# Stick-breaking attention: the later key blocks summed on GpSimd, and one TensorE product per sum

## The chip, the core and the metric

The kernel runs on one core of one Trainium2 chip. The metric is the device time of one execution in microseconds (us), the median of the runs shown. The engines have these names: PE (TensorE, with PEld for its weight loads), ACT (ScalarE), DVE (VectorE), POOL (GpSimd) and SP (SyncE, which issues DMAs). Each runs its own queue of instructions in order, and they synchronise by semaphores.

## The reference, cut to what matters

The reference is two layers of a model on 512 tokens of width 1024: a mixed state-space and attention block, then a block with a convolution, two gated feed-forward networks and one stick-breaking attention with 16 heads of width 64. The change is in the stick-breaking attention alone:

```python
z = einsum('bhqd,bhkd->bhqk', qblk, kh) * scale
mask = ts[None, :] < tq[:, None]                       # strictly earlier keys
log_1m = where(mask, log_sigmoid(-z), 0.0)
rev = lax.cumsum(log_1m, axis=3, reverse=True)         # over the keys, from the last
log_a = log_sigmoid(z) + (rev - log_1m)
a = where(mask, exp(log_a), 0.0)
out = einsum('bhqk,bhkd->bhqd', a, vh)
```

With s = softplus(z) = -log_sigmoid(-z), log_a is z minus the sum of s over this key and all later keys that the query may see. So each key block needs its own sums within the block (a triangle of ones) and the sums of all later blocks.

## The kernel before

The attention works head by head, keys on the 128 partitions and queries along the free axis. The 512 keys are four blocks kc = 0 to 3 of 128. For block kc only queries from kc*128 on count, so the four regions of one head hold 512, 384, 256 and 128 queries: 1280 columns (`SBC`), in three PSUM banks that `sb_bank(h)` gives, in turn for even and odd heads. `SB_OFF` says where each region starts: block 0 at 0, block 1 at 512, block 3 at 896, block 2 at 1024. `SB_PARTS` cuts the 1280 columns into two parts, first the 768 columns of blocks 1, 3 and 2, then the 512 columns of block 0.

One head h passes these stages:

- PE, `zs(h)`: the logits z into PSUM, with the mask added (L1126, L1129, L1132).
- ACT, `soft(h)`: `EX` = exp(z), all 1280 columns in one instruction (L1706), then log(1 + x) in two parts (L1709).
- DVE, for each part: the softplus made safe for large z, s = max(min(EX, 20), z) (L2524, one operand in SBUF, one in PSUM), announced by `sp_ready`; then a copy rounded to the matmul format, `EXH` (L2527, `sp_hi`). After both parts the remainders `EXL` = s - EXH, also in two parts (L2532, `sp_lo`; both operands in SBUF).
- PE, `tri(h)`: adds minus the sums to z in PSUM. It makes one pass with `EXH` and one with `EXL`. A pass has 9 products: `TRIR[:, 0:P]`, a triangle of -1, on each block's own columns (two of the blocks share one product, L1147), and a broadcast column of -1 for every pair of a block and a later block (L1155). They stream 2560 columns a pass. `tri_done` counts two steps a head: blocks 1 to 3 done, and all done.
- ACT, `weights(h)`: `AW` = exp of the result, in two parts (L1728, `a_ready`).
- PE, `sb_values`: the products with V, for two heads together (L1167): 4 instructions after odd steps, 12 after even ones.
- ACT copies the outputs of two heads (`sb_out_hi`, L1733, `SYH`), and DVE forms their remainders (L2537, `SYL`).

The order on PE is written out by hand: step i does `zs(i)`, `tri(i-1)`, then `sb_values` of two heads earlier (L1174 and after). ACT does `soft(i)`, `weights(i-1)`, outputs. `zs(i)` writes into the PSUM banks that `weights(i-2)` reads, so it waits for `a_ready`; at heads 2 and 3, where there are no values yet, four idle products (L1018) fill the place. In this whole stretch POOL has nothing to do: it waits in `ln_lo("wo", ...)` for the layer norm that comes after the attention. Everywhere else most of the time is three-product matmuls with split weights (L598 to L600).

Elsewhere in the kernel POOL does subtractions of the same kind as those of the change: `ln_lo` (L460) and `weight_lo` (L466), beside DVE's own `split_lo` (L1776, both operands in SBUF).

Of the kernel before, what the change touches and what calls it, by code (L numbers as in the profile page):

```python
# [24 lines left out]
F32 = mybir.dt.float32  # L25
# [6 lines left out]
P = 128  # L32
# [124 lines left out]
def build(nc, w, w_ada, w_gate, c_row, w_small, w_ple, p_t, x_t, par, out):  # L157
    with ExitStack() as ctx:
# [73 lines left out]
        EXL = [at(f"EXL{i}", 36 + 5 * i, [P, SBC], F32R) for i in range(2)]  # L232

# [70 lines left out]
        def rows(t, i, n):  # L304
# [22 lines left out]
        dt_ps, dt_u, ut_ps, dt_e, dt_w, dt_l, da_ready, cs_ps, dt_x, dt_d = (sem(s) for s in (  # L327
            "dt_ps", "dt_u", "ut_ps", "dt_e", "dt_w", "dt_l", "da_ready", "cs_ps", "dt_x", "dt_d"))
# [16 lines left out]
        cst_ready, csp_ps, csx_hi, csx_lo = sem("cst_ready"), sem("csp_ps"), sem("csx_hi"), sem("csx_lo")  # L345
# [6 lines left out]
        tok_free = sem("tok_free")  # L352
        tri_done, a_ready, sb_pv = (sem(s) for s in ("tri_done", "a_ready", "sb_pv"))
# [72 lines left out]
        def _(pool):  # L426
# [102 lines left out]
            for stage in ("pw2", "down0", "wo"):  # L529
                ln_lo(stage, L, X, H)  # L530

# [10 lines left out]
        def _(sp):  # L542
# [40 lines left out]
            sp.wait_ge(sp_lo, 2)  # L583
            loads(SLOT0["wo"] + 1, NSLOTS)
# [9 lines left out]
        def _(pe):  # L594
# [194 lines left out]
            def step_rows():  # L789
                pe.wait_ge(dt_u, 1)  # L790
                for c in range(NT):
                    mm = nc.tensor.transpose(PS[:, 5, c * SMALL:(c + 1) * SMALL], SU[0:SMALL, c * P:(c + 1) * P],
                                             IDENT[0:SMALL, 0:SMALL])
                mm.then_inc(ut_ps, 1)

            def running_sums():
# [6 lines left out]
                for n in range(1, NT):  # L803
# [3 lines left out]
                                 skip_group_check=True).then_inc(cs_ps, 1)  # L807
# [7 lines left out]
            mm.then_inc(csp_ps, 1)  # L815
# [323 lines left out]
            def tri(h):  # L1139

                if h == 0:
                    pe.wait_ge(tri_ready, 1)
                flat = sb_bank(h)

                for ex, ready in ((EXH[h % 2] if h else EXHS, sp_hi), (EXL[h % 2], sp_lo)):
                    pe.wait_ge(ready, 2 * h + 1)
                    nc.tensor.matmul(flat[:, T:2 * T], TRIR[:, 0:P], ex[:, T:2 * T], start=False, stop=True,  # L1147
                                     skip_group_check=True)
                    for kc, jc in ((2, 2), (1, 2), (1, 3), (2, 3), (0, 0), (0, 1), (0, 2), (0, 3)):
                        if (kc, jc) == (0, 0):  # L1150
                            pe.wait_ge(ready, 2 * h + 2)
                        o = SB_OFF[kc] + (jc - kc) * P
                        w = T - jc * P
                        lhs = TRIR[:, 0:P] if kc == jc else TRIR[:, P:P + 1].to_broadcast([P, P])
                        mm = nc.tensor.matmul(flat[:, o:o + w], lhs, ex[:, SB_OFF[jc]:SB_OFF[jc] + w],  # L1155
                                              start=False, stop=True, skip_group_check=True)
                        if ready is sp_lo and (kc, jc) in ((2, 3), (0, 3)):
                            mm.then_inc(tri_done, 1)
# [30 lines left out]
        def _(act):  # L1189
# [114 lines left out]
            act.wait_ge(csp_ps, 1)  # L1304
# [396 lines left out]
            def soft(i):  # L1701
                ex = EX[i % 2] if i else EXS
                act.wait_ge(sz_ps, i + 1)
                if i >= 2:
                    act.wait_ge(sp_lo, 2 * i - 2)
                own.did(a(ex[:], sb_bank(i)[:, 0:SBC], ACT.Exp))  # L1706
                own.settle()
                for cc in SB_PARTS:
                    a(ex[:, cc], ex[:, cc], ACT.Ln, bias=1.0).then_inc(sz_exp, 1)  # L1709
# [57 lines left out]
        def _(dve):  # L1767
# [120 lines left out]
            dve.wait_ge(ut_ps, 1)  # L1888
# [29 lines left out]
            dve.wait_ge(cs_ps, 1)  # L1918
# [711 lines left out]
```

## Time and profile before

| what | value |
|---|---|
| median of 3 runs | 1950.04 us (1949.91 to 1950.57) |
| the profiled execution | 1948.45 us |
| its span, first to last instruction | 1946.7 us |
| busy: PE, DVE, ACT, POOL | 1896.1, 1062.5, 749.7, 175.0 us |
| share of PE in the chain that ended last | 93% |
| mean granted TensorE clock | 0.993 of full speed |

The span is what the trace covers; about 1.8 us of the execution lie around it. Busy times count instructions only, not waits. The chain that ended last follows the last instruction back to whatever released each step. The stick-breaking stretch runs from about 1361 us (first `zs`) to about 1467 us (the first product of the output projection).

### The profile page before, as it was taken

To read this page: it belongs to the slowest core of one execution; us is meant where nothing else is said; L and a number is where in the kernel's file an instruction comes from. 1 tells how busy PE (TensorE), PEld (TensorE's weight loads), DVE (VectorE), ACT (ScalarE), POOL (GpSimd) and SP (SyncE) were. 2 spreads that over 40 slices of the span, in tenths; PEclk is the share of its full clock that TensorE was granted. 3 is DMA by queue.
4 is the path that set the end of the run, shared out by engine and by line. 5 is a ranking of instruction groups with operands and counts; after the bars stand their busy time and mean duration, and the time that the engine had idled before them with its cause. 6 is when DMAs were issued, how large, how long until landed. Compare 5 with 4: busy or idle time off the path is not lost.

```text
span 1946.7 us, 23086 instructions
## 1 busy us (share of the span) xinstructions
PE 1896.1 (97%) x9211; PEld 1526.2 (78%) x9211; DVE 1062.5 (55%) x1279; ACT 749.7 (39%) x993; POOL 175.0 (9%) x123
## 2 busy tenths in 40 slices
PE   6999999999999998999999999999999999999997
PEld 4767788877788765888888888888778888888886
DVE  6874342246535878845555533542686645555434
ACT  5433332244323546442222322543673523232223
POOL 5500000000000445110000000200000200000001
PEclk9999999999999999999999999999999999999998
DMA  9211232211132444122323233222102222323321
GB/s 400 88 66 50 84 105 91 103 64 45 65 108 87 132 132 142 65 87 87 107 86 108 87 108 108 86 88 87 44 1 98 77 97 86 108 86 104 112 89 63
DMA packets 31053, 186.46 MB, mean 96 GB/s; under 512 B 3329, under 2 KB 5505, under 8 KB 10498
## 3 DMA queue, kind: packets, MB, share of 16 engines
q1 hardware_dynamic: 29392, 175.96, 26.8%
q10 hardware_dynamic: 1586, 9.44, 1.2%
q8 instruction: 54, 0.88, 0.2%
q14 instruction: 21, 0.17, 0.0%
HBM read 174.64 MB, written 2.10 MB: 91 GB/s over the span
## 4 chain that ended last, share of the span: by engine, by line
PE 93%; DVE 2%; ACT 2%; issue 1%; POOL 1%; DMA 0%; ACTq 0%; SPq 0%; POOLq 0%; DVEq 0%
PE PS L598 26%; PE PS L600 26%; PE PS L599 26%; PE PS L1155 2%; PE PS L668 1%; PE PS L667 1%; PE PS L666 1%; PE PS L1036 1%; PE PS L960 1%; PE PS L1167 1%; PE PS L979 1%; PE PS L1126 1%; PE PS L1129 1%; ACT WH L1202 1%; PE PS L923 1%
## 5 line engine op out<-in xcount | busy, mean ns | idle before, releaser
L598 PE MATMUL PS<-H,WH 128*128 128x512 f32 (+1 forms) x1616 | 623.4, 386 | 18.7 <-POOL L L497 8.4
L600 PE MATMUL PS<-H,WL 128*128 128x512 f32 (+1 forms) x1616 | 617.0, 382 | 0.0
L599 PE MATMUL PS<-L,WH 128*128 128x512 f32 (+1 forms) x1616 | 616.5, 382 | 0.0
L1776 DVE TENSOR_TENSOR WL<-RAW,WH 128x2048 fp32r<-128x2048 f32 x135 | 313.4, 2322 | 268.3 <-ACT WH L1202 264.0
L598 PEld LDWEIGHTS PS<-H,WH 128*128 128x128 f32 x1616 | 304.9, 189 | 90.0 <-issue 12.6
L1202 ACT ACTIVATE WH<-RAW 128x2048 fp32r<-128x2048 f32 x141 | 269.0, 1909 | 221.2 <-PE PS L600 183.3
L600 PEld LDWEIGHTS PS<-H,WL 128*128 128x128 f32 x1616 | 304.7, 189 | 58.5
L599 PEld LDWEIGHTS PS<-L,WH 128*128 128x128 f32 x1616 | 305.0, 189 | 56.6 <-issue 0.2
L460 POOL TENSOR_TENSOR L<-X,H 128x512 fp32r<-128x512 f32 x32 | 48.9, 1539 | 1273.7 <-ACT H L1580 720.8
L1648 ACT ACTIVATE TT<-TT 128x512 f32<-128x512 f32 x44 | 27.8, 632 | 310.4 <-DVE TT L2469 310.4
L598 PE MATMUL PS<-FH,WH 128*128 128x512 f32 (+1 forms) x376 | 142.8, 380 | 0.0
L600 PE MATMUL PS<-FH,WL 128*128 128x512 f32 (+1 forms) x376 | 141.2, 375 | 0.0
L599 PE MATMUL PS<-FL,WH 128*128 128x512 f32 (+1 forms) x376 | 141.2, 375 | 0.0
L2465 DVE TENSOR_SCALAR TT<-PS,PAR 128x512 f32<-128x512 f32 x44 | 35.6, 810 | 92.6 <-PE PS L600 92.6
L598 PEld LDWEIGHTS PS<-FH,WH 128*128 128x128 f32 x376 | 70.8, 188 | 13.8 <-issue 1.0
L599 PEld LDWEIGHTS PS<-FL,WH 128*128 128x128 f32 x376 | 70.7, 188 | 13.6 <-issue 1.0
L600 PEld LDWEIGHTS PS<-FH,WL 128*128 128x128 f32 x376 | 70.7, 188 | 12.9
L1352 ACT ACTIVATE TT<-PS,PAR 128x512 f32<-128x512 f32 x24 | 16.5, 688 | 149.5 <-PE PS L600 149.5
L2469 DVE SCALAR_TENSOR_TENSOR TT<-PS,PAR,TT 128x511 f32<-128x511 f32 x88 | 65.9, 749 | 12.5 <-DVE TT L2465 6.1
L598 PE MATMUL PS<-YH,WH 128*128 128x512 f32 (+1 forms) x160 | 57.3, 358 | 7.5 <-POOL YL L460 7.5
L2235 DVE SCALAR_TENSOR_TENSOR PS<-HC,PAR,PS 128x512 f32<-128x512 f32 x92 | 62.5, 749 | 0.0
L599 PE MATMUL PS<-YL,WH 128*128 128x512 f32 (+1 forms) x160 | 56.2, 351 | 0.0
(365 smaller groups left out, 2489.0 us busy)
## 6 DMA issues: line engine op xcount, KB each, us to landing
RAW<-w SPq DMA_DIRECT2D x148, 1024.0 KB, 5.0
HS<-HC SPq DMA_DIRECT2D x32, 264.0 KB, 5.0
ADA<-w_ada ACTq DMA_DIRECT2D x4, 1024.0 KB, 23.7
ADA<-w_ada SPq DMA_DIRECT2D x4, 1024.0 KB, 23.1
GA<-w_gate SPq DMA_DIRECT2D x1, 4096.0 KB, 19.8
PWR<-w_ple ACTq DMA_DIRECT2D x2, 1024.0 KB, 4.9
out<-X SPq DMA_DIRECT2D x8, 256.0 KB, 2.1
X<-x_t SPq DMA_DIRECT2D x2, 512.0 KB, 6.4
```

What stands on the lines that cost most here:

```text
L460: nc.gpsimd.tensor_tensor(pair(lo, p, cols(h)), pair(src, p, cols(h)), pair(hi, p, cols(h)).bitcast(F32), ALU.subtract).then_inc(ln_ready, 1)
L598: nc.tensor.matmul(ps, wh, xh, start=start, stop=False, skip_group_check=skip)
L599: nc.tensor.matmul(ps, wh, xl, start=False, stop=False, skip_group_check=skip)
L600: return nc.tensor.matmul(ps, wl, xh, start=False, stop=stop, skip_group_check=skip)
L666: nc.tensor.matmul(ps, H[:, k, cc], wh, start=k == 0, stop=False)
L1155: mm = nc.tensor.matmul(flat[:, o:o + w], lhs, ex[:, SB_OFF[jc]:SB_OFF[jc] + w], start=False, stop=True, skip_group_check=True)
L1202: a(WH[:, p], RAW[:, p], ACT.Copy).then_inc(w_hi, 1)
L1648: a(TT[:, p, :], TT[:, 3, :], ACT.Silu).then_inc(sl_ready, 1)
L1776: v.tensor_tensor(WL[:, p], RAW[:, p], WH[:, p].bitcast(F32), ALU.subtract).then_inc(w_lo, 1)
L2235: own.did(v.scalar_tensor_tensor(cv if n == taps - 2 else dst, src, w_, dst, ALU.mult, ALU.add))
L2465: own.did(v.tensor_scalar(c, gate_ps, w_, dcol("fconv_b", s.val(1, layer * FC)), ALU.mult, ALU.add))
L2469: ins = v.scalar_tensor_tensor(c[:, :, d:T], gate_ps[:, :, 0:T - d], w_, c[:, :, d:T], ALU.mult, ALU.add)
```

## The change

POOL gets a loop over the heads. Once the first part of s is there (`sp_ready`), it forms three sums of 128 queries each in `SUM`: blocks 1 and 2 for query block 2, blocks 2 and 3 for query block 3, and with block 1 added again for query block 3. It rounds them to `SUMH` (`su_hi`) and forms the remainders `SUML` (`su_lo`). `tri` then takes 8 products of 2048 columns a pass in place of 9 of 2560: the products of a block with several later blocks are replaced by one product with their sum. PE waits for `su_hi` or `su_lo` ahead of the first product that uses a sum, in the middle of each pass. The buffers lie in the weight buffers `WH` and `WL` of a slot that is free during the attention. POOL's `ln_lo("wo")` now stands behind the loop, SP waits for `su_hi` ahead of the next weight load into the same half, ACT's `soft` waits for `su_hi` of two heads earlier, and four early semaphores are merged into one to make room.

```diff
+        SUB = 8 * ((SLOT0["wo"] + 1) % 2)
+        SUM = [at(f"SUM{i}", 64 + SUB + 2 * i, [P, 3, P]) for i in range(2)]
+        SUMH = [at(f"SUMH{i}", 68 + SUB + 2 * i, [P, 3, P], F32R) for i in range(2)]
+        SUML = [at(f"SUML{i}", 80 + SUB + 2 * i, [P, 3, P], F32R) for i in range(2)]
...
-            for stage in ("pw2", "down0", "wo"):
+            for stage in ("pw2", "down0"):
                 ln_lo(stage, L, X, H)
+
+            pool.wait_ge(slot_done, SLOT0["v1"] + COUNT["v1"])
+            for h in range(SB_HEADS):
+                ex, su = EX[h % 2] if h else EXS, SUM[h % 2]
+                firsts = ex[:, SB_OFF[1] + P:SB_OFF[2] + P].rearrange("p (n t) -> p n t", n=2)[:, :, 0:P]
+                seconds = ex[:, SB_OFF[2]:SB_OFF[2] + 2 * P].rearrange("p (n t) -> p n t", n=2)
+                pool.wait_ge(sp_ready, 2 * h + 1)
+                if h >= 2:
+                    pool.wait_ge(tri_done, 2 * (h - 1))
+                own.did(nc.gpsimd.tensor_tensor(su[:, 0:3:2, :], firsts, seconds, ALU.add))
+                own.settle()
+                own.did(nc.gpsimd.tensor_tensor(su[:, 1, :], ex[:, SB_OFF[1] + 2 * P:SB_OFF[3]], su[:, 2, :], ALU.add))
+                own.settle()
+                nc.gpsimd.tensor_copy(SUMH[h % 2][:], su[:]).then_inc(su_hi, 1)
+                pool.wait_ge(su_hi, h + 1)
+                nc.gpsimd.tensor_tensor(SUML[h % 2][:], su[:], SUMH[h % 2][:].bitcast(F32),
+                                        ALU.subtract).then_inc(su_lo, 1)
+            ln_lo("wo", L, X, H)
...
             sp.wait_ge(sp_lo, 2)
+            sp.wait_ge(su_hi, 1)
             loads(SLOT0["wo"] + 1, NSLOTS)
...
-                for ex, ready in ((EXH[h % 2] if h else EXHS, sp_hi), (EXL[h % 2], sp_lo)):
+                ones = TRIR[:, P:P + 1].to_broadcast([P, P])
+
+                def add(lhs, o, x):
+                    n = x.shape[-1]
+                    return nc.tensor.matmul(flat[:, o:o + n], lhs, x, start=False, stop=True, skip_group_check=True)
+
+                for ex, su, ready, su_ready in ((EXH[h % 2] if h else EXHS, SUMH[h % 2], sp_hi, su_hi),
+                                                (EXL[h % 2], SUML[h % 2], sp_lo, su_lo)):
+                    sums = su[:].rearrange("p n t -> p (n t)")
                     pe.wait_ge(ready, 2 * h + 1)
-                    nc.tensor.matmul(flat[:, T:2 * T], TRIR[:, 0:P], ex[:, T:2 * T], start=False, stop=True,
-                                     skip_group_check=True)
-                    for kc, jc in ((2, 2), (1, 2), (1, 3), (2, 3), (0, 0), (0, 1), (0, 2), (0, 3)):
-                        if (kc, jc) == (0, 0):
-                            pe.wait_ge(ready, 2 * h + 2)
-                        o = SB_OFF[kc] + (jc - kc) * P
-                        w = T - jc * P
-                        lhs = TRIR[:, 0:P] if kc == jc else TRIR[:, P:P + 1].to_broadcast([P, P])
-                        mm = nc.tensor.matmul(flat[:, o:o + w], lhs, ex[:, SB_OFF[jc]:SB_OFF[jc] + w],
-                                              start=False, stop=True, skip_group_check=True)
-                        if ready is sp_lo and (kc, jc) in ((2, 3), (0, 3)):
-                            mm.then_inc(tri_done, 1)
+                    add(TRIR[:, 0:P], T, ex[:, T:2 * T])
+                    add(TRIR[:, 0:P], SB_OFF[2], ex[:, SB_OFF[2]:SB_OFF[2] + 2 * P])
+                    add(ones, SB_OFF[2] + P, ex[:, SB_OFF[3]:SB_OFF[3] + P])
+                    add(ones, SB_OFF[1] + P, ex[:, SB_OFF[2]:SB_OFF[2] + P])
+                    pe.wait_ge(su_ready, h + 1)
+                    mm = add(ones, SB_OFF[1] + 2 * P, sums[:, 2 * P:3 * P])
+                    if ready is sp_lo:
+                        mm.then_inc(tri_done, 1)
+                    pe.wait_ge(ready, 2 * h + 2)
+                    add(TRIR[:, 0:P], 0, ex[:, 0:T])
+                    add(ones, P, ex[:, SB_OFF[1]:SB_OFF[1] + P])
+                    mm = add(ones, 2 * P, sums[:, 0:2 * P])
+                mm.then_inc(tri_done, 1)
...
                 if i >= 2:
                     act.wait_ge(sp_lo, 2 * i - 2)
+                    act.wait_ge(su_hi, i - 1)
```

The lines left out rename the semaphores `ut_ps`, `cs_ps` and `csp_ps` to further counts of `dt_ps`; PE raises all four in the order in which they are waited for.

## Rows read from the trace of the kernel before

**Rows 1.** Busy time by stretch: stretch, PE, PEld, DVE, ACT, POOL, granted clock, DMA.

```profile
1402.00:1408.00 6.00, 6.00 (x42) 4.57 (x42) 4.44 (x8) 4.22 (x7) 0.00 (x0) 1.00 0.00 0
...
630.00:640.00 10.00, 7.39 (x55) 6.48 (x54) 7.63 (x14) 9.38 (x21) 8.62 (x6) 1.00 0.01 2
```

**Rows 2.** Timeline, one head's way: start, duration, engine, line, operation, count, [idle before].

```profile
1404.29 1.24 ACT L1706 ACTIVATE EX<-PS 128x1280 f32<-128x1280 f32 x1 [1.75 <-PE PS L1132]
...
1406.51 0.95 DVE L2524 SCALAR_TENSOR_TENSOR EX<-EX,PS 128x768 f32<-128x768 f32 x1 [1.49 <-ACT EX L1709]
...
1406.83 1.52 PE L1167 MATMUL PS<-AW,VTOK 128*64 128x384 f32 x12
1406.83 1.28 ACT L1728 ACTIVATE AW<-PS 128x768 f32<-128x768 f32 x2
...
1407.50 0.56 DVE L2527 CAST EXH<-EX 128x768 fp32r<-128x768 f32 x1
...
1408.28 0.91 PE L1126 MATMUL PS<-QL,KS 64*128 64x384 f32 x4
...
1408.69 0.43 DVE L2527 CAST EXH<-EX 128x512 fp32r<-128x512 f32 x1
1409.03 1.55 DVE L2532 TENSOR_TENSOR EXL<-EX,EXH 128x768 fp32r<-128x768 f32 x2
...
1410.29 1.24 ACT L1706 ACTIVATE EX<-PS 128x1280 f32<-128x1280 f32 x1 [0.69 <-PE PS L1132]
```

**Rows 3.** Timeline of PE, end of one EXL pass, cut into short stretches.

```profile
1400.41 0.56 PE L1155 MATMUL PS<-EXL,TRIR 128*128 128x128 f32 x2
...
1400.81 0.34 PE L1155 MATMUL PS<-EXL,TRIR 128*128 128x384 f32 x1
...
1400.99 0.34 PE L1155 MATMUL PS<-EXL,TRIR 128*128 128x256 f32 x2
...
1401.26 1.08 PE L1167 MATMUL PS<-AW,VTOK 128*64 128x512 f32 x4
```

**Rows 4.** Timeline: exponentials of heads 3 and 15, and the values after head 15.

```profile
1387.16 1.24 ACT L1706 ACTIVATE EX<-PS 128x1280 f32<-128x1280 f32 x1 [1.71 <-PE PS L1132]
...
1456.56 1.24 ACT L1706 ACTIVATE EX<-PS 128x1280 f32<-128x1280 f32 x1 [0.69 <-PE PS L1132]
...
1463.76 3.67 PE L1167 MATMUL PS<-AW,VTOK 128*64 128x384 f32 x28
```

**Rows 5.** POOL's groups over the whole span: line, operation, count | busy us, mean ns.

```profile
L466 POOL TENSOR_TENSOR WL<-RAW,WH 128x2048 fp32r<-128x2048 f32 x9 | 41.5, 4610 | 57.1 <-ACT WH L1202 57.1
...
L514 POOL TENSOR_SCALAR_AFFINE_SELECT I<-I 128x32 f32<-128x32 f32 x2 | 0.4, 213 | 0.1
...
L444 POOL TENSOR_SCALAR_AFFINE_SELECT IDENT<-IDENT 128x128 f32<-128x128 f32 x1 | 0.3, 292 | 0.2 <-POOL COLS L440 0.2
```

**Rows 6.** DVE's remainder groups in 1355 to 1480 us, each shape apart.

```profile
L2532 DVE TENSOR_TENSOR EXL<-EX,EXH 128x768 fp32r<-128x768 f32 x15 | 14.3, 951 | 0.0
...
L2532 DVE TENSOR_TENSOR EXL<-EX,EXH 128x512 fp32r<-128x512 f32 x15 | 10.3, 684 | 0.0
```

**Rows 7.** Timeline, DVE where POOL works beside it.

```profile
1526.64 0.68 DVE L2251 TENSOR_TENSOR X<-X,PS 128x512 f32<-128x512 f32 x1
...
1527.96 1.22 DVE L2444 CAST WH<-RAW 128x2048 fp32r<-128x2048 f32 x1
...
1529.22 3.27 DVE L1776 TENSOR_TENSOR WL<-RAW,WH 128x2048 fp32r<-128x2048 f32 x1
```

**Rows 8.** Timeline of POOL in the same stretch, cut into short stretches.

```profile
1526.77 1.29 POOL L460 TENSOR_TENSOR L<-X,H 128x512 fp32r<-128x512 f32 x1 [0.35 <-ACT H L1580]
...
1528.42 1.91 POOL L460 TENSOR_TENSOR L<-X,H 128x512 fp32r<-128x512 f32 x1 [0.36 <-ACT H L1580]
...
1530.30 3.35 POOL L460 TENSOR_TENSOR L<-X,H 128x512 fp32r<-128x512 f32 x1
```

**Rows 9.** Line L1776 over the whole span, from the page's costliest groups.

```profile
L1776 DVE TENSOR_TENSOR WL<-RAW,WH 128x2048 fp32r<-128x2048 f32 x135 | 313.4, 2322 | 268.3 <-ACT WH L1202 264.0
```

More of the change, by code:

```diff
@@ L326, in build @@
         xc_ready = sem("xc_ready")
-        dt_ps, dt_u, ut_ps, dt_e, dt_w, dt_l, da_ready, cs_ps, dt_x, dt_d = (sem(s) for s in (
-            "dt_ps", "dt_u", "ut_ps", "dt_e", "dt_w", "dt_l", "da_ready", "cs_ps", "dt_x", "dt_d"))
+        dt_ps, dt_u, dt_e, dt_w, dt_l, da_ready, dt_x, dt_d = (sem(s) for s in (
+            "dt_ps", "dt_u", "dt_e", "dt_w", "dt_l", "da_ready", "dt_x", "dt_d"))
         tok_ready, bt_ps, bt_ready, cb_ps, cb_ready = (sem(s) for s in (
@@ L344, in build @@
         sele_ready = sem("sele_ready")
-        cst_ready, csp_ps, csx_hi, csx_lo = sem("cst_ready"), sem("csp_ps"), sem("csx_hi"), sem("csx_lo")
+        cst_ready, csx_hi, csx_lo = sem("cst_ready"), sem("csx_hi"), sem("csx_lo")
         ple_in, ple_hi, ple_lo, pg_ready, pg_used = (sem(s) for s in (
@@ L352, in build @@
         tok_free = sem("tok_free")
+        su_hi, su_lo = sem("su_hi"), sem("su_lo")
         tri_done, a_ready, sb_pv = (sem(s) for s in ("tri_done", "a_ready", "sb_pv"))
@@ L793, in step_rows @@
                                              IDENT[0:SMALL, 0:SMALL])
-                mm.then_inc(ut_ps, 1)
+                mm.then_inc(dt_ps, 1)
             def running_sums():
@@ L806, in running_sums @@
                 nc.tensor.matmul(total, ones, DA[:, :, 0:SSM_HEADS], start=False, stop=True,
-                                 skip_group_check=True).then_inc(cs_ps, 1)
+                                 skip_group_check=True).then_inc(dt_ps, 1)
             slot(Step(2), "xbc", (hl, hl), midway=step_rows)
@@ L814, in _ @@
                 mm = nc.tensor.transpose(PS[0:64, 7, c * P:(c + 1) * P], CST[:, c, :], IDENT[:])
-            mm.then_inc(csp_ps, 1)
+            mm.then_inc(dt_ps, 1)
             def xt(i):
@@ L1303, in _ @@
             split_hi(Step(0), 1, 6)
-            act.wait_ge(csp_ps, 1)
+            act.wait_ge(dt_ps, 4)
             a(CSX[0:64], PS[0:64, 7, :], ACT.Copy).then_inc(csx_hi, 1)
@@ L1886, in _ @@
             split_lo(Step(0), 1, 4)
-            dve.wait_ge(ut_ps, 1)
+            dve.wait_ge(dt_ps, 2)
             own.did(v.tensor_copy(UT[:], PS[:, 5, 0:SMALL * NT].rearrange("p (c h) -> p c h", c=NT)))
@@ L1916, in _ @@
             split_lo(Step(0), 1, 5)
-            dve.wait_ge(cs_ps, 1)
+            dve.wait_ge(dt_ps, 3)
             sums = PS[:, 6, 0:24 * NT].rearrange("p (c h) -> p c h", c=NT)
```

## The prediction

> **What bounds the kernel now.** I read the busy time by stretch first, then the timeline of the stick-breaking stretch, then every place in the trace where POOL and DVE work at once. In the attention PE is busy 6.00 of 6.00 us at full granted clock, while POOL has 0.00 [rows 1]. So a shorter PE step is worth something there, and POOL is free. The reader should see in the timeline how one head hangs together [rows 2]. I count from E, the start of a head's exponential on ACT (1404.29). ACT needs two instructions before DVE can form the safe softplus of the first part, whose end I call R: 1406.51 + 0.95 = 1407.46, which is E + 3.17. DVE then rounds part one (starts R + 0.04), forms part two, rounds it (R + 1.23) and makes both remainders (R + 1.57 to R + 3.12). On PE a step with 12 value instructions takes 1.45 us for them (1406.83 to 1408.28), and from the start of `zs` to the next exponential 2.01 us (1408.28 to 1410.29). Heads 3 and 15 lie 69.40 us apart [rows 4], so two heads, a pair, take 69.40 / 6 = 11.57 us. After head 15 nothing overlaps any more: its values begin 1463.76 - 1456.56 = 7.20 us after its E [rows 4].
>
> **What it removes.** Each pass of `tri` streams 512 columns less. At the full clock that is 512 / 2.4 GHz = 0.21 us; the spacings agree, since the 384-column product that goes takes 0.18 us (1400.81 to 1400.99) and 128 further columns about 0.05 [rows 3]. Two passes and 16 heads make 6.8 us. This is the ceiling, if PE stays the bound.
>
> **What it adds: four POOL instructions a head, in a chain.** POOL subtracts two inputs of 512 columns in 1.29 us [rows 8] and of 2048 in 4.61 [rows 5]: 2.16 ns a column and 0.18 us fixed. So the add of 256 costs 0.74 us, that of 128 costs 0.46, the remainder of 384 costs 1.01. The trace has no POOL copy. Its lower bound is the one-input operation, 0.213 us for 32 columns and 0.292 for 128 [rows 5], which makes 0.50 for 384; its upper bound is the two-input price, 1.01. I take 0.50, as a copy has one input. With some 0.09 us between dependent instructions (an estimate from DVE's gaps of 0.03 to 0.04 [rows 2], which I take larger for POOL), the chain alone would end at R + 0.08 + 0.74 + 0.46 + 0.50 + 1.01 + 3 x 0.09 = R + 3.06.
>
> **But it isn't alone.** Just after R, DVE does the kinds of instructions that stop POOL. The subtraction on POOL that takes 1.29 us beside a DVE instruction with one operand in PSUM [rows 7, 8] (1526.64 and 1526.77) took 1.91 when it began under a DVE cast, and ended 1.15 us after that cast's end at 1529.18. DVE's subtraction of two SBUF operands was queued at 1529.22 and took 3.27 us where its mean is 2.32 [rows 9]: it ended 2.16 us after POOL's end at 1530.33. POOL's next one then took 3.35 and ended 1.16 us after DVE's end at 1532.49. So they take turns: each waits for the other's whole instruction, and one that was already waiting is then about 0.13 us shorter. Between two DVE instructions the waiting POOL one came in first. The Trainium skill has this as a rule (SBUF — State Buffer, section "Who interferes with whom"): DVE in a two-port mode, or with two SBUF inputs, and GpSimd share one port pair, and whichever starts first locks the other out for its whole instruction. The trace agrees (3.35 against 1.29), and the rule speaks against this change; by it the sum is the one below. Had the two shared the port, POOL going on at 1 - (3.35 - 1.29) / 3.27 = 0.37 of its speed, the chain would end at about R + 4.9 and the time come out near 1956.6.
>
> The head's casts (0.56 and 0.43 us [rows 2]) and remainders (0.95 and 0.68 [rows 6]) thus alternate with POOL's four instructions. DVE's first cast holds until R + 0.60. Add 256: to R + 1.21. Second cast: R + 1.23 to 1.66. Add 128, waiting: to R + 2.00. First remainder: to R + 2.82. Copy: to R + 3.19. Second remainder: to R + 3.74. POOL's remainder: to **R + 4.63 = E + 7.80**. Another order moves little, as the same work must pass one after the other: were POOL first at R, its part would end earlier, but DVE's second remainder near R + 4.8, and PE needs that too.
>
> **Where it lands.** PE needs `su_lo` in the middle of the second pass. With 0.08 us to wake it (an estimate, from the same gaps), it goes on at E + 7.88. What is left of the pass is today's 1400.41 to 1401.26 without the 384 columns, 0.85 - 0.18 = 0.67 us [rows 3]: E + 8.55. For odd heads 1.45 us of values and 2.01 until the next exponential in the same PSUM banks follow: 12.01 us for the pair, against 11.57. From head 1 to head 15 these are 7 pairs: 7 x 0.44 = 3.1 us. The first pair has the idle products in the values' place, which I count alike. After head 15 the values begin at E + 8.55 in place of 7.20: 1.35 us more, all of it in the open. The sum is **+4.4 us**. PE's 6.8 us go into its own waits, since behind `su_lo` stand the values, the next `zs` and all of ACT's and DVE's next head. On the profiled execution of 1948.45 us that is 1952.9; the median of the runs is 1.6 above that execution, so I forecast **1954.5**.
>
> **Edits at no cost.** ACT's new wait is for a sum of two heads earlier, done some 5 us before. POOL's own wait for `tri_done` is for two heads earlier too. `ln_lo("wo")` behind the loop has work only when the layer norm comes, about 1525 [rows 8], 60 us later. SP's wait holds its next load until the first head's sums, about a microsecond, for weights first used after the attention. The merged semaphores keep their order. At head 0 POOL begins with the end of the `v1` products, when DVE makes the first remainders; the first `tri` ends perhaps 0.5 us later, but head 3 hangs on head 1, which has that much room. Without these covers each would cost its wait once, under 1 us.
>
> The gaps on PE don't bring its clock down: PE would work 11.57 - 4 x 0.21 = 10.7 of 12.0 us, 89%, and it kept the full clock, 2.4 GHz, where it was busy 7.39 of 10 us [rows 1].
>
> **The rivals.**
> - *The sums come in time (not slower).* POOL's chain ends near R + 3.06, because short instructions don't lock DVE and POOL as the long ones do. Then head 1's loop takes E + 3.17 + 3.06 + 0.08 + 0.67 + 1.45 + 2.01 = 10.44 us, less than other limits. ACT's loop is next: exponential to `AW` 2.54 us (1404.29 to 1406.83), its first 768 of 1280 columns 0.77, waking 0.08, `zs` 2.01 [rows 2]: 5.40. A PE step is 6.00 with 12 values and 5.57 with 4, less 0.43 each: 5.57 and 5.14, so 5.57 + 5.40 = 10.97 for a pair. 7 x -0.60 and -0.2 at the end (6.98 against 7.20) give -4.4 us: 1945.6. Against it: the locked rows above. It decides where the chain ends 4.4 / 8 = 0.55 us earlier than I say, at R + 4.08; below that the change gains.
> - *Nothing measurable.* The chain ends about there, R + 3.9 to 4.3: what pairs lose and gain evens out, 1949 to 1952. For it: shorter POOL instructions than worked out, by a few tenths.
> - *Worse.* DVE keeps the port from the second cast through both remainders, which are queued back to back. Then POOL's last three start at R + 3.12 and end 0.33 + 0.09 + 0.50 + 0.09 + 1.01 later, R + 5.14: 0.51 x 8 = 4.1 us more, 1958.6. A copy at the two-input price gives the same.
>
> **How the numbers follow.** The forecast with its own range, 1952.5 to 1957, has 0.58; the sums in time 0.15; nothing measurable 0.13; worse 0.14. A measurement of this kernel tells about 0.2%, 3.9 us, from no change: the lines are 1946.1 and 1953.9. Of the forecast's 0.58, 0.42 lies above the upper line, and with "worse" that makes 0.56 slower. Of "in time", 0.11 lies beyond the lower line. The rest, 0.33, is the same. The range is 1946 to 1960: it leaves out the lower half of the first rival and the far end of the last, some 0.16 together.
>
> **What would show it.** POOL's 256-column add lasts over 1 us, waiting under the cast, and its 384-column remainder ends 4.4 to 4.9 us after R; DVE's 768-column remainder is longer than 0.95; PE waits for POOL ahead of a sum product in most heads; a pair takes about 12.0 us, and the values begin about 8.5 us after E of head 15. I am wrong if POOL's add takes 0.74 beside the cast, or if PE's waits are for ACT.

## The result and the profile after

The changed kernel takes 1958.5 us (median of 6 runs, 1954.1 to 1959.65); the kernel before, beside it on the same chip, 1949.98 us (6 runs, 1949.6 to 1951.21). The ratio is 1.0037, with a 95% interval of 1.0026 to 1.0047. The change makes the kernel slower by 0.37%, which is more than the 0.2% that can be told from no change. The forecast was 1954.5, with a range of 1946 to 1960. The profiled execution of the changed kernel took 1959.24 us, 10.8 more than the one before it (1948.45).

Where those 10.8 us lie is read first from four marks on the timeline: the exponential of head 1, that of head 15, the first values after head 15, and the first split of a weight behind the attention. In the kernel before they stand at 1376.09, 1456.56, 1463.76 [rows 4] and 1470.46:

```profile
1376.09 1.24 ACT L1706 ACTIVATE EX<-PS 128x1280 f32<-128x1280 f32 x1 [1.31 <-PE PS L1132]
...
1470.46 1.92 ACT L1202 ACTIVATE WH<-RAW 128x2048 fp32r<-128x2048 f32 x1 [1.78 <-DVE SYL L2537]
```

The timeline of the changed kernel, ACT and PE, has them here (start, duration, engine, line, operation, count, idle before):

```profile
1379.61 1.24 ACT L1740 ACTIVATE EX<-PS 128x1280 f32<-128x1280 f32 x1 [1.31 <-PE PS L1156]
...
1463.34 1.24 ACT L1740 ACTIVATE EX<-PS 128x1280 f32<-128x1280 f32 x1 [0.69 <-PE PS L1156]
...
1473.21 3.45 PE L1200 MATMUL PS<-AW,VTOK 128*64 128x384 f32 x14
...
1481.43 1.92 ACT L1235 ACTIVATE WH<-RAW 128x2048 fp32r<-128x2048 f32 x1 [1.78 <-DVE SYL L2571]
```

| stretch | before | after | difference | forecast |
|---|---|---|---|---|
| start to exp of head 1 | 1376.09 | 1379.61 | +3.52 | 0 |
| exp of head 1 to exp of head 15 | 80.47 | 83.73 | +3.26 | +3.1 |
| exp of head 15 to the values after it | 7.20 | 9.87 | +2.67 | +1.35 |
| from those values to the weight split | 6.70 | 8.22 | +1.52 | 0 |

Together that is +10.97. So nothing is added behind the weight split, and three questions are left: the 3.5 us before head 1, where the change only merges semaphores and makes the first head's sums, the loop over the heads, and the end of the attention.

**The loop.** One head of the changed kernel, DVE, POOL and the parts of PE that wait for them, from the timeline. It answers to the head in [rows 2]. The softplus part ends at R = 1399.47 + 0.95 = 1400.42:

```profile
1399.47 0.95 DVE L2558 SCALAR_TENSOR_TENSOR EX<-EX,PS 128x768 f32<-128x768 f32 x1 [1.48 <-ACT EX L1743]
...
1400.46 0.56 DVE L2561 CAST EXH<-EX 128x768 fp32r<-128x768 f32 x1
1400.50 1.10 POOL L545 TENSOR_TENSOR SUM<-EX 128x256 f32<-128x256 f32 x1 [1.62 <-DVE EX L2558]
1400.93 0.68 DVE L2558 SCALAR_TENSOR_TENSOR EX<-EX,PS 128x512 f32<-128x512 f32 x1
...
1401.65 0.43 DVE L2561 CAST EXH<-EX 128x512 fp32r<-128x512 f32 x1
1401.68 0.71 POOL L547 TENSOR_TENSOR SUM<-EX,SUM 128x128 f32<-128x128 f32 x1
...
1401.99 2.13 DVE L2566 TENSOR_TENSOR EXL<-EX,EXH 128x768 fp32r<-128x768 f32 x2
1402.46 1.11 POOL L549 CAST SUMH<-SUM 128x384 fp32r<-128x384 f32 x1
...
1403.65 1.34 POOL L551 TENSOR_TENSOR SUML<-SUM,SUMH 128x384 fp32r<-128x384 f32 x1
...
1405.04 0.33 PE L1173 MATMUL PS<-SUML,TRIR 128*128 128x128 f32 x1
```

The reader should see each POOL row start just inside a DVE row and end 0.3 to 0.9 us after it (the first of the two remainders in the DVE row of 1401.99 ends at 1403.21): POOL's four instructions end at R + 1.18, 1.97, 3.15 and 4.57, where the prediction had 1.21, 2.00, 3.19 and 4.63. DVE's two remainders pay too: 2.13 us for the two, 1.55 before [rows 2]. PE's product with `SUML` starts 0.05 us after POOL's remainder ends.

That head lies where the pairs still settle. In the steady part the chain of the forecast, from an odd head's exponential E = 1415.27 to that of two heads later, reads so (timeline, ACT and PE):

```profile
1415.27 1.24 ACT L1740 ACTIVATE EX<-PS 128x1280 f32<-128x1280 f32 x1 [0.69 <-PE PS L1156]
...
1421.64 0.33 PE L1173 MATMUL PS<-SUMH,TRIR 128*128 128x128 f32 x1 [0.36 <-POOL SUMH L549]
...
1423.06 0.33 PE L1173 MATMUL PS<-SUML,TRIR 128*128 128x128 f32 x1
...
1423.83 0.54 PE L1200 MATMUL PS<-AW,VTOK 128*64 128x384 f32 x2
...
1427.28 1.24 ACT L1740 ACTIVATE EX<-PS 128x1280 f32<-128x1280 f32 x1 [0.68 <-PE PS L1156]
```

PE takes `SUML` at E + 7.79, the values start at E + 8.56, and the pair takes 12.01 us; the forecast had 7.88, 8.55 and 12.01. PE waits for POOL in about every other head: between 1380 and 1464 us seven times for `SUMH`, at most 0.6 us, and seven times the weight load for `SUML`, up to 0.2.

The groups of POOL and DVE in 1360 to 1480 us, each shape apart, say that this is every head (busy us, mean ns):

```profile
L551 POOL TENSOR_TENSOR SUML<-SUM,SUMH 128x384 fp32r<-128x384 f32 x16 | 21.1, 1319 | 1.3
L549 POOL CAST SUMH<-SUM 128x384 fp32r<-128x384 f32 x16 | 17.2, 1076 | 1.0
L545 POOL TENSOR_TENSOR SUM<-EX 128x256 f32<-128x256 f32 x15 | 16.6, 1105 | 22.0 <-DVE EX L2558 22.0
```

```profile
L2566 DVE TENSOR_TENSOR EXL<-EX,EXH 128x768 fp32r<-128x768 f32 x15 | 18.2, 1216 | 0.0
L2566 DVE TENSOR_TENSOR EXL<-EX,EXH 128x512 fp32r<-128x512 f32 x15 | 14.8, 985 | 0.0
```

DVE's rows answer to [rows 6], 951 and 684 ns: each remainder is some 0.27 to 0.30 us longer.

**The end.** Busy time by stretch (stretch, PE, PEld, DVE, ACT, POOL, granted clock, DMA), and PE's rows in head 15's first pass. The first row is the kernel before, in the stretch of its own last head; it was granted its full clock there and in all the stretches below:

```profile
1458.00:1464.00 6.00, 5.62 (x33) 4.04 (x33) 4.17 (x7) 3.07 (x5) 0.00 (x0) 1.00 0.01 3
```

```profile
1464.00:1467.00 3.00, 2.67 (x15) 1.52 (x14) 2.35 (x4) 2.97 (x5) 0.93 (x2) 1.00 0.00 0
1467.00:1470.00 3.00, 1.07 (x6) 0.89 (x6) 2.97 (x5) 0.17 (x1) 2.78 (x4) 0.91 0.00 0
1470.00:1473.00 3.00, 3.00 (x12) 2.69 (x11) 0.20 (x1) 0.58 (x1) 1.06 (x1) 0.50 0.03 5
1473.00:1476.00 3.00, 3.00 (x15) 1.61 (x16) 0.00 (x0) 0.82 (x2) 0.00 (x0) 0.50 0.00 0
1476.00:1479.00 3.00, 3.00 (x21) 1.50 (x18) 1.38 (x2) 1.75 (x3) 0.00 (x0) 0.95 0.00 0
```

```profile
1467.16 0.79 PE L1173 MATMUL PS<-EXH,TRIR 128*128 128x512 f32 x4 [0.50 <-DVE EXH L2561]
...
1469.71 0.47 PE L1173 MATMUL PS<-SUMH,TRIR 128*128 128x128 f32 x1 [1.76 <-POOL SUMH L549]
```

In the loop the scores of the next head stand ahead of these products in PE's queue and fill the time; in the last head there is no next one. So PE waits 0.50 and then 1.76 us in the open, and from shortly before 1470 to shortly after 1476, nearly 7 us by these shares, it is granted half its clock, 1.2 GHz. This is not in the forecast.

### The profile page after: what moved, and what is told of

It reads as the page before. It is cut to its first block, busy times and chain, and to the rows that moved or that the text cites. A ratio compares the mean times of both kernels' runs of the same rounds, so it can differ in the third digit from the quotient of the medians.

```text
span 1957.5 us, 23102 instructions
## 1 busy us (share of the span) xinstructions
PE 1902.3 (97%) x9179; PEld 1527.3 (78%) x9179; DVE 1072.4 (55%) x1279; ACT 750.9 (38%) x993; POOL 242.8 (12%) x187
## 4 chain that ended last, share of the span: by engine, by line
PE 90%; DVE 3%; ACT 3%; POOL 2%; issue 1%; DMA 1%; SPq 0%; ACTq 0%; POOLq 0%; DVEq 0%
PE PS L622 26%; PE PS L624 25%; PE PS L623 25%; PE PS L692 1%; PE PS L691 1%; PE PS L690 1%; PE PS L1060 1%; PE PS L984 1%; PE PS L1003 1%; PE PS L1200 1%; PE PS L1173 1%; ACT WH L1235 1%; PE PS L947 1%; DVE WL L1810 1%; POOL SUM L545 1%
## 5 line engine op out<-in xcount | busy, mean ns | idle before, releaser
L622 PEld LDWEIGHTS PS<-FH,WH 128*128 128x128 f32 x376 | 70.8, 188 | 13.9 <-issue 1.0
```

The lines of the kernel that those rows point to most:

```text
L622: nc.tensor.matmul(ps, wh, xh, start=start, stop=False, skip_group_check=skip)
```

## The experiments

The theory behind the first ones: POOL's late sums cost the loop its +3.3, the halved clock costs the end about 2.7, and the first 3.5 us are not the change's. Rivals for each stand in the expectations.

**Both kernels again, unchanged.** No edit.

> The changed kernel as it is, profiled a second time. Theory: it loses some 3.3 us in the attention (0.45 us a pair of heads) and some 4 us at the attention's end, where TensorE falls to half its clock; the further 3.5 us that the first profile shows before 105 us come from how the first loads land and need not return. Then this profile is 7 us above the kernel before and its attention begins near 1361 us as before. Rival: the early 3.5 us belong to the change (a longer POOL program, or other semaphores); then they are here again and in every kernel that has the POOL loop.

> The kernel before, profiled a second time, as the measure of how much two profiles of one kernel differ ahead of the attention. Theory of loads that land by chance: the first exponential of head 1 may lie up to 3.5 us later than at 1376.1 us. Rival (the early loss belongs to the change): within 0.5 us of 1376.1.

The changed kernel: 1957.44 us (5 runs, 1956.24 to 1958.42), ratio 1.0039 (1.0025 to 1.0054). The kernel before, one run: 1952.45. The exponentials of heads 1 and 15, first the changed kernel, then the kernel before (timelines):

```profile
1377.15 1.24 ACT L1740 ACTIVATE EX<-PS 128x1280 f32<-128x1280 f32 x1 [1.31 <-PE PS L1156]
...
1460.80 1.24 ACT L1740 ACTIVATE EX<-PS 128x1280 f32<-128x1280 f32 x1 [0.68 <-PE PS L1156]
```

```profile
1380.10 1.24 ACT L1706 ACTIVATE EX<-PS 128x1280 f32<-128x1280 f32 x1 [1.31 <-PE PS L1132]
...
1460.56 1.24 ACT L1706 ACTIVATE EX<-PS 128x1280 f32<-128x1280 f32 x1 [0.68 <-PE PS L1132]
```

The loop and the end come again (83.65 and 17.99 to the weight split, against 83.73 and 18.09), the late start does not. In the kernel before, this profile reaches head 1 at 1380.10, 4.0 us later than the first profile of the very same kernel. Nor can the first head's sums be the reason: the exponential of head 0 comes before them, at 1364.59 before and 1368.11 after, 3.52 us apart already, and that of head 1 follows 11.50 us later in all four profiles. So the 3.5 us belong to the execution, not to the change: a difference of two single profiles has to be taken from mark to mark. All later experiments are read that way, beside their medians.

**The sums beside the old triangle.** POOL makes its sums, the nine old products of each pass stay, and nobody needs the sums but a wait ahead of the last values:

```diff
-                for ex, su, ready, su_ready in ((EXH[h % 2] if h else EXHS, SUMH[h % 2], sp_hi, su_hi),
-                                                (EXL[h % 2], SUML[h % 2], sp_lo, su_lo)):
...
+                for ex, ready in ((EXH[h % 2] if h else EXHS, sp_hi), (EXL[h % 2], sp_lo)):
...
+                    for kc, jc in ((2, 2), (1, 2), (1, 3), (2, 3), (0, 0), (0, 1), (0, 2), (0, 3)):
...
+            pe.wait_ge(su_lo, SB_HEADS)
             sb_values(SB_HEADS - 2, (1, 2, 3))
```

> POOL forms all sums as in the change, but tri uses none of them and takes the 9 products of before; PE waits only once, for the last sum, ahead of the last values. Theory (the loss comes from waiting for the sums): a pair is back at 11.57 us and the end at 7.2 us after the last exponential with the clock full, though POOL and DVE still lock each other out and the remainders still take 2.1 in place of 1.55 us; so the attention is as long as before, within 0.5 us, and the time within 1 us of the kernel before, plus what the early loads may add. Rival (POOL's use of the port slows DVE, and DVE sets the pace): a pair stays at 12.0 us or more and the time 3 us or more above.

1950.93 us (10 runs, 1949.15 to 1952.74), ratio 1.0004 (0.9994 to 1.0014). Head 1 to head 15 takes 80.46, as before, although POOL's groups are as slow as in the changed kernel:

```profile
L551 POOL TENSOR_TENSOR SUML<-SUM,SUMH 128x384 fp32r<-128x384 f32 x16 | 21.1, 1322 | 1.3
```

So DVE's longer remainders cost nothing in the loop of nine products. What costs is that PE waits for the sums. The end is not quite as before: the values after head 15 come 7.71 us after its exponential, not the expected 7.20.

**POOL after DVE.** POOL's four instructions start when DVE's last remainder of the head is done, so that none of them starts under a copy or a remainder of DVE:

```diff
-                pool.wait_ge(sp_ready, 2 * h + 1)
+                pool.wait_ge(sp_lo, 2 * h + 2)
```

> POOL begins a head's sums only after DVE's last remainder of that head. Theory: then no instruction of POOL is locked out (0.74, 0.46, 0.50 and 1.01 us), DVE's remainders are back at 0.95 and 0.68 us, and the chain ends at R + 3.12 + 0.08 + 0.74 + 0.46 + 0.50 + 1.01 + 3 x 0.09 = R + 6.2; by the same loop a pair takes 3.17 + 6.2 + 0.08 + 0.67 + 1.45 + 2.01 = 13.6 us, 2.0 more than before: 14 us in the attention, 3 at its end and some 3 for the slow clock there, 1970 in all. Rival (the sums' end does not set the pace, PE's own work or the port does): no later than the change itself, 1954 to 1960.

1972.26 us (4 runs, 1970.96 to 1977.14), ratio 1.0123 (1.0106 to 1.0139). POOL's rows in one head (timeline) are now its undisturbed prices:

```profile
1431.41 0.73 POOL L545 TENSOR_TENSOR SUM<-EX 128x256 f32<-128x256 f32 x1 [3.02 <-DVE EXL L2566]
1432.23 0.46 POOL L547 TENSOR_TENSOR SUM<-EX,SUM 128x128 f32<-128x128 f32 x1
...
1432.75 0.50 POOL L549 CAST SUMH<-SUM 128x384 fp32r<-128x384 f32 x1
...
1433.33 1.00 POOL L551 TENSOR_TENSOR SUML<-SUM,SUMH 128x384 fp32r<-128x384 f32 x1
```

0.73, 0.46, 0.50 and 1.00, against 1.10, 0.71, 1.11 and 1.34 beside DVE; the prediction had worked out 0.74, 0.46, 0.50 and 1.01. DVE's two remainders are back at 1.55. Two heads take 13.64 us in the steady stretch (1432.73 to 1446.37), as expected: the time follows the end of POOL's chain. Once, around 1414, the granted clock fell to 0.56 and two heads took 15.2.

**PE kept busy in the last head.** Seven products of 512 columns that nobody reads, in the place where PE waits 1.76 us for head 15's sums:

```diff
                     add(ones, SB_OFF[1] + P, ex[:, SB_OFF[2]:SB_OFF[2] + P])
+                    if h == SB_HEADS - 1 and ready is sp_hi:
+                        pe.wait_ge(a_ready, 2 * h)
+                        idle(PS[:, 6, :], KS[:, SB_HEADS - 1, :], 7)
                     pe.wait_ge(su_ready, h + 1)
```

> The change, with seven idle products of 512 columns on TensorE in the last head, in the place where it waits for that head's rounded sums (1.76 us in the first profile). Their results are not used. Theory: the wait of the last head is 1.35 us longer than before, and the rest of the 4 us lost at the attention's end, 2.7 us, is the clock at half speed for some 7 us, which the empty wait brought about; with the products in it the clock stays full, the first weight split after the attention comes 15.3 us after the last exponential (18.0 in the second profile of the change, 13.9 before), and the time is 2.7 us below the change's, near 1954.7. Rival: the clock falls all the same, or the loss at the end is the chain itself; then 18 us and 1957.

1954.91 us (7 runs, 1953.88 to 1956.41), ratio 1.0025 (1.0014 to 1.0036). Busy time by stretch, same columns as above:

```profile
1467.00:1470.00 3.00, 2.95 (x18) 2.18 (x20) 0.52 (x1) 1.13 (x2) 1.34 (x1) 1.00 0.02 5
1470.00:1473.00 3.00, 2.93 (x27) 1.50 (x23) 1.38 (x2) 1.42 (x4) 0.00 (x0) 1.00 0.00 0
```

The clock stays whole, head 1 to head 15 is unchanged at 83.73, and from the exponential of head 15 to the weight split it takes 15.27 us in place of 18.09. The halved clock was therefore worth 18.09 - 15.27 = 2.8 us (2.7 against the second profile's 17.99). What remains over the kernel before is 15.27 - 13.90 = 1.37 us, and the forecast for the end was 1.35.

**Two sums in place of three.** Only the two sums that need one addition: three POOL instructions, on 256 columns, and eight products of 2176 columns a pass. In the second kernel heads 0 and 15 keep the old nine products:

```diff
-                own.did(nc.gpsimd.tensor_tensor(su[:, 0:3:2, :], firsts, seconds, ALU.add))
-                own.settle()
-                own.did(nc.gpsimd.tensor_tensor(su[:, 1, :], ex[:, SB_OFF[1] + 2 * P:SB_OFF[3]], su[:, 2, :], ALU.add))
+                own.did(nc.gpsimd.tensor_tensor(su[:], firsts, seconds, ALU.add))
...
-                    add(ones, P, ex[:, SB_OFF[1]:SB_OFF[1] + P])
+                    outer = lambda t, o: t[:, o:o + 4 * P].rearrange("p (n t) -> p n t", n=2)[:, :, 0:P]
+                    nc.tensor.matmul(outer(flat, P), ones, outer(ex, SB_OFF[1]), start=False, stop=True,
+                                     skip_group_check=True)
```

> POOL forms two sums a head in place of three (block 1 with block 2 for query block 2, block 2 with block 3 for query block 3): three instructions, an add, a copy and a remainder of 256 columns each, and the query block 3 of block 1 goes to TensorE by itself. A pass streams 2176 columns. Theory by turns at the port: DVE's first cast to R + 0.60, add to 1.18, second cast to 1.66, copy (0.40) to 1.93, first remainder to 2.75, POOL's remainder to 3.36, DVE's second remainder to R + 3.9; the latter is what comes last, and PE goes on with 1024 columns after it: a pair takes 3.17 + 3.9 + 0.08 + 0.55 + 1.45 + 2.01 = 11.17 us, 0.40 less than before. 2.8 us less over the attention, 0.5 more at its end: 1947.7, or 1950.4 if the clock falls at the end. Rival (any POOL work beside DVE costs a few tenths a head): a pair stays above 11.6 us and the time above 1951.

> As the kernel with two sums, but heads 0 and 15 take the 9 products of before, so that the attention begins and ends as before. Theory: the 2.8 us of the pairs in between are kept and the end costs nothing, with the clock full: 1947.2, faster by 0.14%. Rival (PE's or ACT's own chain sets the pace already at 11.5 us a pair): no gain, 1950.

1950.9 us (11 runs, ratio 1.0001, 0.9991 to 1.001) and 1949.93 (11 runs, ratio 0.9995, 0.9986 to 1.0004). The sums now come in time: PE waits for POOL once in the first, 0.5 us in the last head, and never in the second. And yet two heads take 11.54 us (1412.79 to 1424.33), not the 11.17 expected: both misses, by the same step. From the exponential of head 15 to the weight split they take 14.77 and 14.23 us, also more than expected (some 14.4 and 13.9). PE's values wait for another engine, as the view of the waits shows for 1380 to 1475 us in the first of the two (engine, line, releaser: us in total, times, longest), and its timeline:

```profile
PE PS L1200 <- DVE SYL L2571: 2.1, 6, 0.5
PE PS L1171 <- POOL SUMH L547: 0.5, 1, 0.5
```

```profile
1436.97 1.40 DVE L2571 TENSOR_TENSOR SYL<-PS,SYH 64x512 fp32r<-64x512 f32 x2
...
1438.52 1.08 PE L1200 MATMUL PS<-AW,VTOK 128*64 128x512 f32 x4 [0.33 <-DVE SYL L2571]
```

DVE's remainders, 2.30 us for the two beside POOL, put off the two `SYL` remainders of the finished heads (every other head), and those put off PE's values by 0.33 and DVE's next softplus part. That was a guess at the cause as yet, tried further below.

**All sum products last.** Three sums as in the change, but the four products that take sums stand behind all others of a head:

```diff
-                    pe.wait_ge(su_ready, h + 1)
-                    mm = add(ones, SB_OFF[1] + 2 * P, sums[:, 2 * P:3 * P])
...
+                for su, su_ready in ((SUMH[h % 2], su_hi), (SUML[h % 2], su_lo)):
+                    sums = su[:].rearrange("p n t -> p (n t)")
+                    pe.wait_ge(su_ready, h + 1)
+                    mm = add(ones, SB_OFF[1] + 2 * P, sums[:, 2 * P:3 * P])
```

> The change with the products of the sums moved to the end of tri: first both passes without them, then the products of the rounded sums, then those of their remainders. POOL's work is the same. Theory (PE's wait stands too early in its queue; what counts is the work behind it): after su_lo at E + 7.8 only 384 columns are left, 0.2 us in place of 0.67, so a pair takes 11.5 us as before; the end is 0.8 us longer than before, and if the clock falls there 2.7 more: 1951 to 1954. Rival (the place of the wait doesn't matter): a pair stays at 12.0 and the time at 1957.

1952.55 us (10 runs, 1950.22 to 1954.43), ratio 1.001 (1.0001 to 1.002). Two heads take 11.68 us (1414.87 to 1426.55); the clock stays whole at the end, too, and the stretch to the weight split is 14.97. So the position of the products alone gives back most of the loss, with POOL as late as ever: 2.5 us of it in the loop (81.23 in place of 83.73) and 3.1 at the end, where most of it is the clock.

**`SYL` ahead of the remainders.** DVE's two `SYL` instructions, moved in front of the same head's `EXL` remainders, in the two-sum kernel and, as a control, alone in the kernel before:

```diff
-                    for n, cc in enumerate(SB_PARTS):
-                        dve.wait_ge(sp_hi, 2 * i + n + 1)
-                        v.tensor_tensor(EXL[i % 2][:, cc], ex[:, cc], exh[:, cc].bitcast(F32),
-                                        ALU.subtract).then_inc(sp_lo, 1)
                 for h in (i - 4, i - 3) if i >= 4 and i % 2 == 0 else (i - 3, i - 2) if i == SB_HEADS + 1 else ():
...
                                     SYH[pb:pb + 64, h // 2, :].bitcast(F32), ALU.subtract).then_inc(so_lo, 1)
+                if i < SB_HEADS:
+                    for n, cc in enumerate(SB_PARTS):
+                        dve.wait_ge(sp_hi, 2 * i + n + 1)
+                        v.tensor_tensor(EXL[i % 2][:, cc], ex[:, cc], exh[:, cc].bitcast(F32),
+                                        ALU.subtract).then_inc(sp_lo, 1)
```

> Two sums in heads 1 to 14 as in the run before it, and VectorE's two SYL remainders of the heads before (1.40 us in every other head) put ahead of that head's two EXL remainders instead of behind them. Theory A, VectorE sets the rhythm of the two-sum kernel (SYL ends at 1414.26, VectorE's next softplus part starts 0.58 us late and TensorE's values 0.33 late): two heads fall from 11.54 to about 11.2 us, first exp of head 1 to that of head 15 takes 78.0 instead of 80.07, the time is 1947.5 to 1948. Rival B, the loop over ScalarE and TensorE has no triangle in it: exp 1.24, softplus 1.36, AW 1.28, then TensorE's scores of the next head 2.0, in all 5.7 to 5.85 a head: two heads stay at 11.4 to 11.5, the time is 1949 to 1950. Rival C, EXL comes too late: it starts at about E+0.72 behind SYL instead of at E-1.11, TensorE's EXL pass waits some 0.6 us in every other head, two heads take 11.7 to 12.1, the time is 1951 to 1954.

> The kernel before with that move of VectorE's SYL remainders alone, the control. Theory A and rival B: in the kernel before TensorE's EXH pass is longer by its three products, so EXL is wanted some 0.3 us later; EXL comes 0 to 0.35 us late in every other head: two heads at 11.57 to 11.9 us, time 1950 to 1952.5. Rival C: two heads at 11.9 or more, time over 1952.5.

1950.01 us (11 runs, ratio 0.9996, 0.9987 to 1.0005) and 1950.6 (11 runs, ratio 1.0003, 0.9994 to 1.0012). Two heads take 11.57 us in the first (1411.88 to 1423.45). PE waits for `SYL` no longer, but for `EXL` (timeline):

```profile
1412.36 1.56 DVE L2589 TENSOR_TENSOR EXL<-EX,EXH 128x768 fp32r<-128x768 f32 x2
...
1413.38 0.80 PE L1187 MATMUL PS<-EXL,TRIR 128*128 128x512 f32 x4 [0.32 <-DVE EXL L2589]
```

None of the three expectations of the two-sum kernel fits: theory A (11.2) falls, and 11.57 lies between B and C. The control's two heads take 11.67 us, as expected (11.57 to 11.9), so the move costs 0.1 even without POOL. `SYL` was not the whole reason; when it goes first, the remainders are late by as much.

**Sums for nothing.** What the triangle could gain at best: the products of sums take other columns that are there already, and POOL does nothing. In the second kernel ACT's softplus is shortened as well:

```diff
-                for ex, su, ready, su_ready in ((EXH[h % 2] if h else EXHS, SUMH[h % 2], sp_hi, su_hi),
-                                                (EXL[h % 2], SUML[h % 2], sp_lo, su_lo)):
-                    sums = su[:].rearrange("p n t -> p (n t)")
+                for ex, ready in ((EXH[h % 2] if h else EXHS, sp_hi), (EXL[h % 2], sp_lo)):
+                    sums = ex[:, T:T + 3 * P]
...
-                    pe.wait_ge(su_ready, h + 1)
```

```diff
-                    a(ex[:, cc], ex[:, cc], ACT.Ln, bias=1.0).then_inc(sz_exp, 1)
+                    c = slice(cc.start, cc.start + 2 * P)
+                    a(ex[:, c], ex[:, c], ACT.Ln, bias=1.0).then_inc(sz_exp, 1)
```

> Sums for nothing: the changed triangle, but its four products of a sum take three key blocks of EXH and EXL itself instead (so the triangle's sums are not computed, the output is not the reference's), and GpSimd makes no sums. TensorE's columns are those of the change, nobody waits for GpSimd, VectorE's remainders are alone at the port. Theory A, TensorE's columns set the rhythm, as the forecast's case of sums in time took it: 0.425 us less a head, two heads at 10.7 us, first exp of head 1 to that of head 15 74.5 instead of 80.47, time 1943 to 1946. Theory B, the loop over ScalarE (exp 1.24, softplus 1.36, AW 1.28) and TensorE's next scores (2.0) takes over at once, at 5.68 to 5.8 a head as the two-sum runs showed: two heads at 11.3 to 11.45, the stretch 79.0 to 79.7, time 1948.5 to 1950.

> The same, and ScalarE's two softplus instructions of each head take 256 columns each instead of 768 and 512 (the other columns keep the exp, the output is not the reference's): some 0.7 us less of ScalarE a head, from 1.36. Theory B: the loop over ScalarE falls to some 5.0 us a head, TensorE's columns bind again, two heads at 10.6 to 10.9, the stretch 74.3 to 76.3, time 1943 to 1946. Theory A with its loop not binding: the same time as the run before it, whatever that is, since TensorE set it already. A third, VectorE's chain per head of about 4.9 us and its waits set it: two heads stay within 0.2 us of the run before it at 11.3 to 11.5.

1948.06 us (11 runs, 1946.54 to 1948.6), ratio 0.9989 (0.998 to 0.9998), and 1946.09 (11 runs, 1943.96 to 1948.3), ratio 0.9978 (0.9969 to 0.9987). With sums for nothing, head 1 to head 15 takes 78.20 us, 2.3 less than before, and two heads 11.21. Theory A (10.7, 1943 to 1946) falls; theory B named the right size but was 0.1 us a pair too high. One pair of it in the timeline:

```profile
1416.32 1.39 PE L1156 MATMUL PS<-EXH,TRIR 128*128 128x512 f32 x8
1416.54 1.24 ACT L1720 ACTIVATE EX<-PS 128x1280 f32<-128x1280 f32 x1 [1.66 <-PE PS L1139]
1417.54 1.35 PE L1156 MATMUL PS<-EXL,TRIR 128*128 128x512 f32 x8
...
1418.82 1.52 PE L1181 MATMUL PS<-AW,VTOK 128*64 128x384 f32 x12
...
1422.27 1.24 ACT L1720 ACTIVATE EX<-PS 128x1280 f32<-128x1280 f32 x1 [0.68 <-PE PS L1139]
...
1424.52 1.08 PE L1181 MATMUL PS<-AW,VTOK 128*64 128x512 f32 x4
...
1425.66 0.67 PEld L1133 LDWEIGHTS PS<-QL,KS 64*128 64x128 f32 x4 [0.95 <-ACT AW L1742]
...
1427.76 1.24 ACT L1720 ACTIVATE EX<-PS 128x1280 f32<-128x1280 f32 x1 [1.66 <-PE PS L1139]
```

The two halves of a pair have different limits. With twelve value products PE runs through without a wait, 5.73 us from exponential to exponential, where the kernel before took 6.00 [rows 2]: the triangle's columns count there, and give 0.27. With four value products the scores of the next head wait for ACT's `AW` instead: this half takes 5.49, where the kernel before took 5.57, and gains only 0.08. With ACT's softplus shorter by 0.64 us, the first half stays at 5.73 and the second goes from 5.49 to 5.28, 76.48 us in all. That a shorter ACT chain helps only where PE waited for ACT bears this out. It brought less than the expected 10.6 to 10.9 a pair (11.01). That is not a wait that was left, for PE is busy all through a pair (busy time by stretch, same columns as above):

```profile
1416.75:1427.76 11.01, 11.01 (x73) 8.07 (x73) 9.30 (x15) 7.56 (x13) 0.00 (x0) 1.00 0.01 1
```

The weight load of the scores still waits 0.81 us for `AW`, but behind the value products, while they run, as it does in the kernel before (up to 0.8 us, with PE busy 6.00 of 6.00 us). So 11.01 is PE's own time for a pair with the shorter triangle, 0.56 less than the 11.57 of before, and DVE, busy 9.30 of it, is not what binds.

## Why the prediction was right, and where it was not

The sign, the place and the mechanism were right; one term of the sum was too small. The time, 1958.5, lies in the wide range, but above the forecast's own 1952.5 to 1957. It falls beside the 1958.6 of the rival "Worse", and not by its mechanism: POOL's chain ended at R + 4.57, not at R + 5.14. That the wide range took it in is luck, for its upper end was there for a later chain, and what filled it was a halved clock that the prediction had put at nothing.

1. *POOL's prices and the turns at the port: right.* Alone its instructions take 0.73, 0.46, 0.50 and 1.00 us (POOL after DVE); beside DVE the chain ends at R + 4.57 where R + 4.63 was forecast. To gain anything, the first rival needed the chain to end before R + 4.08. DVE's share was forecast as a remainder over 0.95 us, and is 1.216 on the mean. The rule of the Trainium skill that the prediction weighed (SBUF — State Buffer, section "Who interferes with whom") held here: a copy of 384 columns that takes 0.50 us alone takes 1.08 on the mean.
2. *The loop: right.* +3.26 us against +3.1, and 12.01 us a pair against 12.01. One sign of it was too strong: PE waits for POOL in about every other head, not in most. That it is PE's wait for late sums, and not DVE's slower work, is shown by the sums beside the old triangle, which cost nothing in the loop (80.46), by POOL after DVE, which moves the pair to 13.64 with the end of POOL's chain, and by the sum products put last, which bring it to 11.68.
3. *The end of the attention: the term that was mis-sized.* The prediction put 1.35 us on it and said that "the gaps on PE don't bring its clock down". In the loop that holds, with a granted clock of 1.00 and PE busy 11.56 of 12.00 us in 1412 to 1424. In the last head it does not: PE waited 0.50 and 1.76 us, was busy 1.07 us of 1467 to 1470, and was granted 1.2 GHz for nearly 7 us; the values came 9.87 us after E of head 15, where about 8.5 was forecast. The whole end measured +4.19, of which 2.8 is the clock (shown by the idle products) and 1.37 the wait that was forecast. The argument took one average for all heads, and the last head has nothing to fill its wait.
4. *The sum.* 4.4 forecast; 3.26 + 4.19 = 7.45 measured from mark to mark, and 8.5 between the medians, 7.5 in the repeat (1957.44 and 1949.98). The difference of up to 1.1 us is inside what single executions vary by before the attention (head 1 between 1376.09 and 1380.10 in two profiles of the kernel before), and was not settled further.
5. *The ceiling and the first rival: too generous.* The prediction took 0.21 us a pass, 6.8 us in all. With sums for nothing and ACT's softplus shortened, PE works without a wait, as before, and a pair takes 11.01 in place of 11.57 us: 0.56 for four passes, 0.14 a pass, and by that some 4.5 us for the 32 passes. A single `EXH` pass agrees: 0.13 shorter (1427.20 to 1428.55 in the trace before, 1.35 us; 1416.32 to 1417.54 with sums for nothing, 1.22). Why it is 0.14 and not 0.21 no run takes apart. With ACT as it is, every other head waits for ACT and a pair takes 11.21. So the 1945.6 us of the first rival were not to be had by this change: sums for nothing give 1948.06. The same overrating is behind the misses of the two-sum kernels: they were expected at 11.17, below a floor that is no lower than 11.21.
6. *Between 11.21 and 11.54.* The two-sum kernel loses up to 0.33 us a pair to POOL's sums, even in time. Some 0.1 of it can be its own columns, 128 more a pass, which by [rows 3] are some 0.05 us a pass and count in the half that PE binds. The rest it loses behind `SYL` and, with `SYL` first, behind `EXL`, so DVE's time at the port is the likely cause; no run took it away from the two-sum triangle alone, and this split stays an argument.

No version beats the kernel before by more than 0.2% while computing the same: the best, two sums in the inner heads, is 0.9995 of it (0.9986 to 1.0004).

## What to carry to other kernels

Before moving work to GpSimd beside a busy VectorE, lay the two engines' instructions in turns on paper: that schedule met the trace within 0.06 us over four instructions, where the undisturbed prices were 1.5 us too early. A product that needs a late operand belongs behind all products that don't, which by itself took the ratio from 1.0037 to 1.001 here, in part because the clock then stayed whole. And price the last turn of a loop apart from the others, with its own waits and its own granted clock.

## What the runs showed of the hardware

- TensorE's granted clock fell to 1.2 GHz after waits of 0.50 and 1.76 us in one head, with PE busy 1.07 of 3.00 us, stayed there for nearly 7 us, and cost 2.8 us; in the loop of the same kernel, where no single wait of PE for POOL was over 0.6 us, it stayed at 1.00. With POOL after DVE it fell once in the loop as well (0.56 in 1413 to 1416), after PE had been busy 1.52 of 3.00 us.
- Two profiles of one kernel reached the same instruction 4.0 us apart (1376.09 and 1380.10), and the whole of it was there before head 0's exponential (1364.59 and 1368.60); from head 1 on they agree within 0.01 us over 80 us.
